# Four cores without a share of the work turn a loop of 400 clears of a buffer

### Which function is being tuned?

```python
xn = rms_norm(hp, norm_pre_mix)
q, k, v, gb, gc, hc = split_proj(xn @ w_in)
a = swa_prompt(q, k, v, attn_sinks, bias_band, mask_band)   # window of 128 keys, 16 heads of 64
u = gc * hc
c = gb * causal_conv(u_ext, conv_w, L)                      # three taps
mix = jnp.concatenate([a, c], axis=-1) @ w_out
hp = hp + rms_norm(mix, norm_post_mix)
hp = hp + rms_norm(swiglu(rms_norm(hp, norm_pre_ffn), w_gate, w_up, w_down), norm_post_ffn)
# the same for the sample tokens, with the cache as their keys and values
```

### What does the change do?

After the block that the working cores run, VectorE's program gets a second `If`. Where the core has no share of the work, VectorE turns a counted loop of 400 turns. Each turn writes zeros to all of `part_a0` and then has a drain, which holds VectorE's program until the write has ended. The working cores' instructions stay as they are.

```diff
+TURNS = 400
...
+            with dve.If(dve.partition_id() % STEP != WORKING):
+                with dve.Fori(0, TURNS):
+                    nc.vector.memset(part_a0[:], 0.0)
+                    nc.vector.drain()
```

### What did one profiled run look like?

The page is one execution under the profiler, slowest core; times in us unless marked ns, Lnnn a source line. Parts: engine busy times, 40 slices in busy tenths (PEclk is TensorE's granted clock), DMA queues, the critical chain, the costliest instruction groups (busy, mean ns, idle before and its releaser), DMA issues.

```text
span 538.0 us, 11571 instructions; the slowest of 8 cores (7.0 to 538.0 us)
## 1 busy us (share of the span) xinstructions
PE 495.4 (92%) x5351; PEld 182.4 (34%) x5351; DVE 327.2 (61%) x234; ACT 49.7 (9%) x129; POOL 15.2 (3%) x29
## 2 busy tenths in 40 slices
PE   4899999999999999999796998799999999889895
PEld 3453356656533333232131221124333332222221
DVE  1021005302982479399377858759779599999963
ACT  3111013300200330100010010001000010000001
POOL 3000130000100000000000000000000000000000
PEclk9989999999999999999999999999999999999999
DMA  7999999999999979999998999789999999999911
GB/s 285 416 421 373 345 420 415 414 364 325 343 408 412 400 279 421 414 420 420 415 380 315 381 403 390 247 289 376 414 417 420 421 420 421 420 420 422 421 82 62
DMA packets 29616, 199.49 MB, mean 371 GB/s; under 512 B 3515, under 2 KB 3725, under 8 KB 8960
## 3 DMA queue, kind: packets, MB, share of 16 engines
q1 hardware_dynamic: 28368, 195.57, 91.6%
q0 software_dynamic: 1056, 2.96, 1.6%
q10 hardware_dynamic: 144, 0.22, 0.1%
HBM read 197.24 MB, written 1.50 MB: 369 GB/s over the span
## 4 chain that ended last, share of the span: by engine, by line
PE 52%; DMA 44%; DVE 1%; SPq 1%; issue 1%; ACT 0%
PE ps L618 41%; DMA ring<-in_weights 40%; PE ps L613 5%; DMA ring<-in_narrow 4%; PE ps L578 2%; PE ps L532 2%; DVE part_a L875 1%; SPq L336 1%; PE ps L769 0%; PE ps L753 0%; PE ps L758 0%; PE ps L589 0%; PE ps L732 0%; DVE y_sb L1016 0%; DVE zg L860 0%
## 5 line engine op out<-in xcount | busy, mean ns | idle before, releaser
L618 PE MATMUL ps<-ring,xf 128*32 128x512 f32 (+1 forms) x1976 | 203.6, 559 | 19.2 <-DMA ring<-in_weights 16.8
L618 PEld LDWEIGHTS ps<-ring,xf 128*32 128x32 f32 x1976 | 59.7, 109 | 156.6 <-issue 100.0
L618 PE MATMUL ps<-ring,h_op 128*32 128x512 f32 x896 | 100.4, 594 | 7.5 <-DMA ring<-in_weights 7.5
L875 DVE SCALAR_TENSOR_TENSOR part_b<-ring,h_op,part_b 128x2048 f32<-128x2048 f32 x38 | 87.7, 2348 | 6.6 <-DMA ring<-in_weights 6.6
L618 PE MATMUL ps<-ring,xt 128*32 128x256 f32 x1536 | 88.9, 389 | 2.3 <-DMA ring<-in_weights 2.3
L875 DVE SCALAR_TENSOR_TENSOR part_a<-ring,xf,part_a 128x2048 f32<-128x2048 f32 (+1 forms) x36 | 76.2, 2170 | 7.1 <-DMA ring<-in_weights 6.5
L875 DVE SCALAR_TENSOR_TENSOR part_b<-ring,xf,part_b 128x2048 f32<-128x2048 f32 (+1 forms) x34 | 71.8, 2160 | 9.3 <-DMA ring<-in_weights 8.0
L618 PEld LDWEIGHTS ps<-ring,xt 128*32 128x32 f32 x1536 | 49.4, 112 | 38.2 <-issue 5.1
L618 PEld LDWEIGHTS ps<-ring,h_op 128*32 128x32 f32 x896 | 27.0, 109 | 78.7 <-issue 43.7
L618 PE MATMUL ps<-ring,mix 128*32 128x512 f32 x336 | 37.0, 593 | 0.0
L613 PE MATMUL ps<-ring,xt 128*32 128x512 f32 x224 | 28.1, 595 | 0.0
(11 more groups left out here) (141 smaller groups left out, 179.7 us busy)
## 6 DMA issues: line engine op xcount, KB each, us to landing
ring<-in_weights SPq DMA_DIRECT2D x160, 1024.0 KB, 26.6
ring<-in_narrow SPq DMA_DIRECT2D x32, 768.0 KB, 21.3
x_q<-in_x_in SPq DMA_DIRECT2D x1, 1024.0 KB, 19.2
x_q<-in_x_in SPq DMA_DIRECT2D x1, 768.0 KB, 5.1
bias<-bias_rows POOLq DMA_DIRECT2D x2, 384.0 KB, 10.3
gain<-in_gains POOLq DMA_DIRECT2D x1, 768.0 KB, 16.0
out_y_q<-y_sb SPq DMA_DIRECT2D x3, 256.0 KB, 2.0
kc<-in_cache_k POOLq DMA_DIRECT2D x1, 256.0 KB, 6.9
```

The lines of the kernel that those rows point to most:

```text
L618: mm = nc.tensor.matmul(acc(s_, g)[GN * j:GN * j + GN], operand(s_, g, k), ring[:, c % RING, at:at + n], start=opens, stop=k == last and n ...
L875: nc.vector.scalar_tensor_tensor(out=into, in0=ring[:, c % RING, 0:n], scalar=x, in1=into, op0=ALU.mult, op1=ALU.add).then_inc(summed, 1)
```

### How fast was the old version?

| what | value |
|---|---|
| median of 3 executions | 537.27 us |
| the profiled execution: its own time, and its span on core 1 | 539.79 us, 538.0 us |
| PE, DVE, ACT busy on core 1 | 495.4, 327.2, 49.7 us |
| HBM read on core 1 | 197.24 MB, 369 GB/s over the span |
| chain that ended last on core 1 | PE 52%, DMA 44%, DVE 1% |

### What was predicted before the run?

The prediction took an idle core's serial VectorE loop to set the time: 400 turns of about 2.55 us are 1,020 us, and with 7 us of start and end about 1,030 us, range 890 to 1,220 us.

### What happened to the run time?

The kernel now needs 92.8% more time.

The kernel after takes 1,038.82 us (median of 4 executions, 1,038.47 to 1,038.98); before it was 538.29 us in the same comparison. The ratio is 1.928, 95% interval 1.921 to 1.935. The time nearly doubled.

A forecast was written before the change was run, and what follows sets the result against it.

The forecast's parts named there:

- a serial loop on cores that had nothing to do: Cores 0, 2, 4 and 6: 400 turns of about 2.55 us, 1,020 us, make an idle core the slowest.
- The clear: VectorE's zeroing of `part_a0` in each turn: one element at a time, 2.2 to 2.35 us.
- The rival, a clear at twice the rate: Idle cores' loop: 400 x 1.28 = 511 us plus 7 us, other steps hidden, time stays 538 us; chance within 0.5% 0.06.
- The loop: Drain, counter, compare and jump back around each clear: four steps of about 0.06 us, 0.25 us, an estimate.
- the turn of 2.55 us: One turn on an idle core's VectorE, clear and the steps around it: about 2.55 us.
- a turn that grows by some tenths of a us: Jump back on the idle cores: if it fetches instructions again, each turn grows so, stretching the range upward.
- Start and end: Idle core's time outside the 400 turns: 7 us, from core 0's 7.2 us before.
- the working cores should stay near 538 us: Working cores: the change touches nothing on them, so their time should stay near 538 us.

### Why was the prediction right, and the step that failed?

**What sets the time.** The main cause is a serial loop on cores that had nothing to do. 400 turns of 2.5625 us are 1,025 us, almost twice the 508 us that the working cores need, and the metric is the slowest core. The kernel went from 538.29 to 1,038.82 us; 1,030 us with a range of 890 to 1,220 us had been forecast. With 200 turns in place of 400 the idle cores' span was 524.2 us in place of 1,037.2 us, which is 2.565 us for each turn left out. The mechanism was the one forecast, and the time came within 1% of the number.

**The clear.** The prediction took it to go one element at a time, 2.2 to 2.35 us. The drain behind the clear held for 2.21 us. With the clear at half its width it held for 1.14 us and the whole kernel took 612.43 us: 1.04 ns an element. The rival, a clear at twice the rate that would have left the time at 538 us, is ruled out by both. The Trainium skill ("VectorE: DVE Perf Modes", section "Zero memsets can be issued as uint32 (trn2)") has one cycle per element for a memset whatever the type, and the same page's section "Specifications" has VectorE at 0.96 GHz; by an estimate from the two an element takes 1.04 ns. These runs agree with it.

**The loop.** The prediction put the steps around the clear at 0.25 us, four times the gap of 0.06 us between two clears on GpSimd. They are 0.36 us. With four clears and drains written out in each turn, the trace shows 0.09 us between two drains inside a turn and 0.36 us at its end, so that 0.27 us go to the counter, the compare and the jump back. That kernel took 958.56 us, 80 us less for 300 jumps fewer. The term was 0.11 us too small, and the clear, taken at 2.30 us inside the sum, 0.09 us too large, so the turn of 2.55 us came out right in part because two small errors cancelled. The prediction also allowed for a turn that grows by some tenths of a us because instructions are fetched again. Nothing that large was seen: all that the jump back costs is within the 0.27 us, and the turns stay at 2.56 us from the first to the last. The Trainium skill ("Advanced Engine Details and Errata", section "Control Flow Timing") gives about 51 ns for an unconditional branch and about 108 ns for a compare with a branch. In the trace the loop's own two instructions stand with 0.04 and 0.06 us, neither of them near 108 ns, and 0.17 us pass after the second until the next drain begins. What a turn of the loop costs here is the 0.27 us measured.

**Start and end.** 7 us were allowed, the whole span of an idle core before. The first clear begins at 12.5 us, and an execution's time is 1.8 us over the span, so 14 us was the size. Most of what is missing is the added `If` itself, which the prediction left out: two of its steps last 2.72 and 1.81 us on core 0, and with a loop on core 0 alone cores 2, 4 and 6, which skip it, ended at 11.1 to 12.2 us and not at 7 to 8 us. The prediction's parts add up to 1,027 us, which it rounded to 1,030 us; 7 us more here and 400 x 0.0125 = 5 us more from the turns make the 1,039 us.

**The failed step: "the working cores should stay near 538 us".** They did not, though none of their instructions changed. Core 1 went from 538.0 to 507.7 us, and the other working cores were at 508 to 510 us before and after. This had no part in the time, because the idle cores ended later still, but it turns the sign where the loop is shorter: 200 turns took 526.01 us, ratio 0.978, where a core that stays at 538 us would have given no gain. The runs show what goes with it. Where the four idle cores ended at 7 to 8 us (kernel before) one working core took 533 to 542 us; where they ended at 133 us (400 turns of a drain alone) it took 550 to 557 us; where all four ended at 486 us or later, with clears or without, no working core was above 510 us. 1,560 turns of the drain alone, which write nothing, gave 511.36 us, ratio 0.946 (0.943 to 0.948), on a chip whose slow core in the kernel before was 7. So writing to SBUF isn't needed to spare the core; that all four idle cores run on nearly to its end is enough. In the slow core's trace the weights come in at 364 GB/s between 300 and 400 us, against 417 GB/s in the kernel after, with the granted clock at 1.00 in both, and TensorE waits 26.7 us for weights in all, against 8.2 us.

**What stays open.** Why the weights come in more slowly once idle cores have ended isn't shown: core 0's own trace has no instruction left by then, and a cause outside the program isn't excluded. Between 133 and 486 us no end of the idle cores was tried. The chips differ too: the drain alone was run with 400 turns on the chip whose slow core is 1, and with 1,560 turns on the one whose slow core is 7. That the slow core shares something with the idle core beside it was only argued. With 185 turns of the clear on core 0 alone the kernel took 541.13 us, as before, but on the chip whose slow core is 7. The Trainium skill ("HBM Reference", section "Specifications (TRN2)") says that the two cores of a memory domain share its bandwidth; no run here shows who the other user would be.

### What carries over to other kernels?

Where the metric is the slowest core, a core without work has a budget, the span of the busiest one; work on it is free up to there and adds one to one beyond it. Idle cores that ended at 488 us left the time at 511 us, set by the working cores; those that ended at 524 and 1,037 us set it themselves. Price such a loop on VectorE by turns times (what the drain holds for + 0.36 us), which was 2.21 + 0.36 us here, and take an operation without a row of its own from the nearest rows of its shape, with a bound on either side. And when one core of several with the same program is slower than the others, compare its bandwidth with theirs in the same stretch before looking for the cause in its program: here 30 us of 538 had nothing to do with its instructions, and a loop that merely kept the idle cores going until about 487 us took 29 us off (540.08 us before and 511.36 us after, on another chip).

### What did the runs show of the hardware that was not expected?

- A clear's record is shorter than the clear. The record says 1,765 ns for 2,048 elements and 912 ns for 1,024, 0.83 ns an element, while the drain and the time of the kernel show 2.21 and 1.14 us, 1.04 ns an element. The record begins 0.44 us after the drain has begun to hold (512.22 and 511.78 us) and ends with it; at half the width it begins 0.23 us after (300.53 and 300.30 us). Busy time from such records, 68% here, reads low.
- When all idle cores ended early, one working core took 23 to 49 us longer than the 508 to 510 us of the others; its trace shows slower weight transfers. With idle cores that ended at 133 us it was slower (550 to 557 us) than with idle cores that ended at 7 to 8 us (533 to 542 us, same chip). The core that is hit was core 1 on one chip and core 7 on another, in 7 executions of the kernel before on each.
- A turn of a loop that holds a drain alone costs 0.30 us on VectorE, and as much in 1,560 turns as in 400: (488.5 - 11.5) / 1,560 = 0.306 us, and (133.2 - 11.5) / 400 = 0.304 us, with the 11.5 us an estimate.
- An added `If` costs microseconds even where it isn't taken: cores that skip it ended at 11.1 to 12.2 us, and at 7 to 8 us without it.
